# A hybrid pooling and S5 block on eight cores: readout on the quarters of the array, and gelu's output turned on TensorE

## The chip, the cores and the metric

One Trainium2 chip, eight cores, one launch. Each core computes 128 of the 1024 rows of the output; nothing is exchanged between cores. The metric is the device time in microseconds (us) of the slowest core. Two runs of the kernel before gave 849.41 and 854.5 us, median 851.95.

## What is computed

All in float32. `u_ssm` are 1024 channels in 64 groups of 16; each group drives a 64-dim complex diagonal state, forward and backward, which is read out and goes through gelu and a gated linear unit (GLU):

```
h    = rmsnorm(x, norm_g) * (1 + scale) + shift
proj = h @ in_w                               # u_pool | u_ssm | z
hs_f, hs_b = s5_scan(u_ssm, forward), s5_scan(u_ssm, backward)
y    = Re(C_f hs_f) + Re(C_b hs_b)            # "readout"
y    = gelu(y + d_skip * u_ssm)
y1, y2  = split(y @ glu_w + glu_b)
branch  = concat(pool_mix(u_pool), y1 * sigmoid(y2)) * silu(z)
x    = rmsnorm(x + gate * (branch @ out_w), final_g)
```

## The kernel before

The program is written out by hand, engine by engine, with semaphores. Tokens are cut into sub-chunks of L = 8; a core's own 128 tokens are OC = 16 sub-chunks. The 64 groups are worked in NQ = 16 quads of GQ = 4 groups; four quads make a batch (GB = 16 groups), of which there are NBAT = 4.

The last half of the program has two stages. In the **quad stage** each quad q goes round a loop over four engines. GpSimd makes a table ET; TensorE turns it (`turn_e`, L638) into the first four PSUM banks; ScalarE copies it to E (L868); TensorE multiplies E by the inputs X (`states`, L647) into the same banks; VectorE multiplies and copies out of them (`slots`, L1263 to L1269) and thereby lets `turn_e` of the next quad begin; then it sums them (L1273) and makes the readout tables F of the next quad (`readout_tables`, L1240 to L1252). At every fourth quad VectorE also makes the states H of a batch (`scan`). `strips` (L662, 24 matmuls with 16 stationary columns whose outputs go to partitions 0, 32, 64 and 96) makes the taps that a direct product needs; ScalarE copies them to `strip` (L862), and SP lays them out in Mt with eight DMAs (`lay_taps`, L427). Between these steps TensorE works at "units": pieces of the large matmuls (z, pool, and `out_w` and `glu_w` at the end), each with 1 MiB of weights that SP loads in two halves of 128 partitions (L385 and L389) into a ring, three slots in the quad stage and six in the end stage. A slot's half is loaded again once TensorE has used it.

`readout(b, first, last)` is the product with H and X: for each of the 16 groups of a batch three matmuls (L681, L682, L683). The 128x128 table (Mt or F) is stationary and the 16 sub-chunks move, so the result has 128 partitions (t, h) and 16 columns for each group, in PSUM bank 5. Batches 0, 1 and 2 are read out in the next batch's quads 1 and 2, two quads each, between `states` and `turn_e`; the last one behind the fourth unit of the end stage. `gelu` (ScalarE, L875) takes the bank to `yst`, and eight DMAs (L879) write it to `y_scr` in DRAM. For the GLU the channels must be on the partitions: SP reads `y_scr` back in one DMA (L412), ScalarE reorders it (L917), and TensorE waits for that ahead of the bias of the GLU (L613) and its eight units (L617).

The **end stage** is the ring of 24 units: `out_w` 0 to 6, `glu_w` 0 to 7, `out_w` 7 to 15 (the last four column by column, L733). What sets its order on SP is `unit_load`, called in unit order; behind the load of the third `glu_w` unit it waits until `y_scr` is stored.

Of the kernel before, what the change touches and what calls it, by code (L numbers as in the profile page):

```python
# [44 lines left out]
XRING = 7  # L45
# [5 lines left out]
def hybrid_block(nc, a, out):  # L51
# [6 lines left out]
    with es:  # L58
# [5 lines left out]
        y_scr = scratch("y_scr", [SW, L, OC])  # L64
# [119 lines left out]
        X = q4("X", [128, XRING, GQ, NC])  # L184
        Mt += [q4("Mt2", [128, GQ, L * SH])]
        dif_at = Y + 12 * ROW
# [16 lines left out]
        Mt += [q7("Mt3", [128, GQ, L * SH])]  # L203
        yst = q7("yst", [128, GB, OC])
# [11 lines left out]
        p4 = region(x_at, x_at + 4 * XRING * GQ * NC)  # L216
        yT_in = p4("yT_in", [128, SW // 128, OWN])
        yT = p4("yT", [128, SW // 128, OWN])
# [41 lines left out]

        UNIT_COST = {"pool": 4, "pool_turn": 2, "pool_mix": 4, "z": 4.5, "branch_turn": 0}
# [28 lines left out]
        Y_DMAS = 16 * L  # L290
# [18 lines left out]
        def _(sp):  # L309
# [62 lines left out]
            def unit_load(u):  # L372
                kind, i, j = UNITS[u]
                if u in TURN:
# [4 lines left out]
                    elif s >= RING3:  # L379
# [3 lines left out]
                    src = {"z": lambda: a["w_z"][i, j], "pool": lambda: a["w_pool"][pool_group(i), j],  # L383
                           "glu": lambda: a["glu_w"][i], "out": lambda: a["out_w"][i]}[kind]()
                    sp.dma_start(w3[s][:, 0:D // 2], src[:, 0:D // 2]).then_inc(sm(f"half_loaded{s}"), 16)  # L385
                    if HAD[u] is not None:

                        sp.wait_ge(sm("unit_used"), HAD[u] + 1)
                    sp.dma_start(w3[s][:, D // 2:], src[:, D // 2:]).then_inc(sm(f"unit_loaded{s}"), 16)  # L389
# [75 lines left out]
        def _(pe):  # L465
# [92 lines left out]
            def unit(u):  # L558
                kind, i, j = UNITS[u]
                if u in TURN:  # L560
                    w = w3[SLOT[u]]
                    pe.wait_ge(sm(f"half_loaded{SLOT[u]}"), 16 * (LOADS[u] + 1))

                def middle(mm):

                    mm.then_inc(sm("half_used"), 1)
                    pe.wait_ge(sm(f"unit_loaded{SLOT[u]}"), 16 * (LOADS[u] + 1))
# [39 lines left out]
                elif kind == "glu":  # L607
                    if i == 0:
                        pe.wait_ge(sm("yT_ready"), 1)
# [60 lines left out]
            def readout(b, first, last):  # L670
                if first == 0:
                    for s in range(2):
                        pe.wait_ge(sm(f"m_loaded{s}"), 16 * L * QB // 2 * (b + 1))
                    pe.wait_ge(sm("hs_ready"), b + 1)
                    if b > 0:
                        pe.wait_ge(sm("y_evicted"), b)
                for i in range(GQ * first, GQ * last):
                    q, g = QB * b + i // GQ, i % GQ
# [5 lines left out]
                    if g == GQ - 1:  # L684
                        mm.then_inc(sm("quad_read"), 1)

            turn_e(0)
            for q in range(NQ):
# [11 lines left out]
                if q + 1 < NQ:  # L700
                    turn_e(q + 1)
                strips(q)
# [3 lines left out]
            for u in range(FILL, FILL + 4):  # L706
                unit(u)
# [850 lines left out]
```

## Time and profile before

| | |
|---|---|
| median of the two runs | 851.95 us |
| time of the profiled execution | 851.53 us |
| its span, core 5, the slowest of 8 (829.2 to 849.7) | 849.7 us |
| mean granted TensorE clock of that core | 0.862 |
| TensorE matmul busy | 667.3 us, 79% |
| VectorE busy | 563.3 us, 66% |
| ScalarE busy | 198.1 us, 23% |
| GpSimd busy | 308.0 us, 36% |
| moved by DMA | 152.72 MB, mean 180 GB/s |

The profile is of one execution; times in it count from the start of the core's span. The span leaves out 1.8 us of the execution's own time. A granted clock of 1 is 2.4 GHz, 0.5 is 1.2 GHz. PE is TensorE, DVE is VectorE, ACT is ScalarE, POOL is GpSimd, SPq is the queue of SyncE, which issues most DMAs. An fp32 matmul counts as two instructions in the trace. Of the 16 DMA engines the profile shows only the mean.

### The profile page before, as it was taken

To read this page: it belongs to the slowest core of one execution; us is meant where nothing else is said; L and a number is where in the kernel's file an instruction comes from. 1 tells how busy PE (TensorE), PEld (TensorE's weight loads), DVE (VectorE), ACT (ScalarE), POOL (GpSimd) and SP (SyncE) were. 2 spreads that over 40 slices of the span, in tenths; PEclk is the share of its full clock that TensorE was granted. 3 is DMA by queue.
4 is the path that set the end of the run, shared out by engine and by line. 5 is a ranking of instruction groups with operands and counts; after the bars stand their busy time and mean duration, and the time that the engine had idled before them with its cause. 6 is when DMAs were issued, how large, how long until landed. Compare 5 with 4: busy or idle time off the path is not lost.

```text
span 849.7 us, 11005 instructions; the slowest of 8 cores (829.2 to 849.7 us)
## 1 busy us (share of the span) xinstructions
PE 667.3 (79%) x4240; PEld 455.6 (54%) x4240; DVE 563.3 (66%) x799; ACT 198.1 (23%) x359; POOL 308.0 (36%) x391
## 2 busy tenths in 40 slices
PE   1666978786799989899284919984985995999994
PEld 0111645555677768788253607743974883653441
DVE  5323759637288959988689899898989988000105
ACT  1613130403344443321211201212130131001011
POOL 1000000000125081727798887893985630000000
PEclk9985899997899999989697968897888877776997
DMA  8989687661779975134554623686377217945961
GB/s 235 336 257 277 210 270 219 218 217 19 204 210 258 271 202 131 45 109 161 137 139 128 181 89 84 157 206 194 106 193 211 81 26 187 292 134 166 338 243 49
DMA packets 108030, 152.72 MB, mean 180 GB/s; under 512 B 27717, under 2 KB 81989, under 8 KB 106057
## 3 DMA queue, kind: packets, MB, share of 16 engines
q1 hardware_dynamic: 86794, 136.82, 54.9%
q10 hardware_dynamic: 19456, 6.82, 3.7%
q0 software_dynamic: 1728, 8.39, 3.4%
q8 instruction: 33, 0.54, 0.3%
q14 instruction: 19, 0.16, 0.1%
HBM read 136.79 MB, written 11.01 MB: 174 GB/s over the span
## 4 chain that ended last, share of the span: by engine, by line
PE 50%; DVE 20%; DMA 16%; POOL 6%; SPq 3%; issue 3%; ACT 1%; DVEq 0%; ACTq 0%; POOLq 0%
DMA ada_buf<-in_ada_mod 8%; PE ps L485 6%; PE ps L486 5%; PE ps L487 5%; PE ps L627 5%; PE ps L617 4%; DMA y<-in_xT 4%; PE ps L579 3%; DVE h_lo L1103 3%; PE ps L647 3%; DMA gate_w<-in_ada_gate 2%; PE ps L589 2%; PE ps L525 2%; PE ps L638 2%; PE ps L683 2%
## 5 line engine op out<-in xcount | busy, mean ns | idle before, releaser
L485 PE MATMUL ps<-h_hi,w_hi 128*128 128x512 f32 (+1 forms) x384 | 146.8, 382 | 25.3 <-DVE h_lo L1103 23.3
L486 PE MATMUL ps<-h_lo,w_hi 128*128 128x512 f32 (+1 forms) x384 | 143.1, 373 | 0.0
L487 PE MATMUL ps<-h_hi,w_lo 128*128 128x512 f32 (+1 forms) x384 | 141.9, 369 | 0.0
L485 PEld LDWEIGHTS ps<-h_hi,w_hi 128*128 128x128 f32 x384 | 77.0, 201 | 51.1 <-DVE h_lo L1103 20.3
L638 PE MATMUL ps<-ident,ET 128*128 128x128 f32 x128 | 27.8, 389 | 75.8 <-DVEq L1271 53.4
L487 PEld LDWEIGHTS ps<-h_hi,w_lo 128*128 128x128 f32 x384 | 76.8, 200 | 12.0
L486 PEld LDWEIGHTS ps<-h_lo,w_hi 128*128 128x128 f32 x384 | 77.1, 201 | 10.9
L1103 DVE SCALAR_TENSOR_TENSOR h_lo<-y,mod,h_hi 128x1024 fp32r<-128x1024 f32 x48 | 72.8, 1517 | 0.0
L868 ACT ACTIVATE E<-ps 128x256 f32<-128x256 f32 x64 | 19.4, 391 | 202.3 <-PE ps L638 195.1
L638 PEld LDWEIGHTS ps<-ident,ET 128*128 128x128 f32 x128 | 23.0, 208 | 81.1 <-issue 56.6
L1376 POOL DMA_DIRECT2D w_raw<-in_w_ssm x8 | 4.5, 559 | 170.6 <-PE ps L487 170.4
L579 PE MATMUL ps<-w,h_own 128*128 128x512 f32 x128 | 60.0, 613 | 0.0
L525 PE MATMUL ps<-ada_buf,cs 128*2 128x256 f32 x512 | 43.2, 453 | 20.8 <-DMA ada_buf<-in_ada_mod 18.7
L1336 DVE TENSOR_TENSOR sg<-ps,sg 128x512 f32<-128x512 f32 x2 | 1.4, 688 | 85.0 <-ACT sg L921 85.0
L627 PE MATMUL ps<-w,brT 128*128 128x512 f32 x96 | 47.0, 649 | 11.0 <-ACT brT L885 9.7
L772 ACT ACTIVATE h_hi<-y,mod 128x1024 fp32r<-128x1024 f32 x48 | 54.7, 1139 | 0.0
L1273 DVE TENSOR_REDUCE sred<-TV 128x80 f32<-128x1280 f32 x32 | 46.1, 1481 | 2.3
L1461 POOL TENSOR_TENSOR ET<-TG 128x512 f32<-128x512 f32 x32 | 44.7, 1397 | 2.5
L1095 DVE TENSOR_TENSOR w_lo<-w_raw,w_hi 128x768 fp32r<-128x768 f32 x24 | 26.2, 1090 | 27.4 <-POOLq L1383 15.6
L1460 POOL TENSOR_TENSOR TG<-bq,pwe 128x512 f32<-128x512 f32 x32 | 42.7, 1336 | 0.0
L471 PE MATMUL ps<-sq,ones 128*32 128x320 f32 x128 | 19.6, 741 | 29.5 <-ACT sq L746 29.5
L647 PEld LDWEIGHTS ps<-X,E 128*128 128x128 f32 x256 | 38.5, 199 | 6.3 <-issue 6.1
(239 smaller groups left out, 1271.8 us busy)
## 6 DMA issues: line engine op xcount, KB each, us to landing
ada_buf<-in_ada_mod SPq DMA_DIRECT2D x64, 512.0 KB, 6.9
gate_w<-in_ada_gate SPq DMA_DIRECT2D x32, 512.0 KB, 8.0
w<-in_w_z SPq DMA_DIRECT2D x32, 512.0 KB, 6.2
w<-in_out_w SPq DMA_DIRECT2D x32, 512.0 KB, 10.2
y<-in_xT SPq DMA_DIRECT2D x8, 1280.0 KB, 19.2
w<-in_w_pool SPq DMA_DIRECT2D x16, 512.0 KB, 6.2
w<-in_glu_w SPq DMA_DIRECT2D x16, 512.0 KB, 9.1
w_raw<-in_w_ssm SPq DMA_DIRECT2D x48, 128.0 KB, 4.5
```

The lines of the kernel that those rows point to most:

```text
L485: pe.matmul(dst, wh, ah, start=start, stop=False, skip_group_check=True)
L486: pe.matmul(dst, wh, al, start=False, stop=False, skip_group_check=True)
L487: return pe.matmul(dst, wl, ah, start=False, stop=stop, skip_group_check=True)
L525: mm = pe.matmul(ps[32 * q:32 * q + 2, 7, ADA], cs[:, k, :], ada_buf[n % 4][:, q, :], start=k == 0, stop=k == KT - 1)
L579: mm = pe.matmul(ps[:, 7, :], h_own[:, k, :], w[:, NB * kk:NB * (kk + 1)], start=k == 0, stop=k == KT - 1)
L627: mm = pe.matmul(ps[:, n, :], brT[:, i, :], w[:, NB * n:NB * (n + 1)], start=i == 0, stop=False)
L638: mm = pe.transpose(ps[:, g, 128 * ri:128 * (ri + 1)], ET[:, q % 2, ri, g, :, :].rearrange("p t h -> p (t h)"), ident[:, :])
L647: mm = pe.matmul(ps[:, g, NC * ri:NC * (ri + 1)], E[:, q % 2, g, ri, :], X[:, s, g, :], start=True, stop=True)
L772: act.activation(h_hi[s][:, TC:], y[:, k, TC:], ACT.Identity, bias=mod[:, 1, k, 0:1]).then_inc(sm("h_hi_ready"), 1)
L1103: STT(h_lo[s][:, TC:], y[:, k, TC:], mod[:, 1, k, 0:1], hi[:, TC:], ALU.add, ALU.subtract).then_inc(sm("h_ready"), 1)
L1273: e = dve.tensor_reduce(sred[:, i, :, :].rearrange("p g s -> p (g s)"), t.rearrange("p g s c -> p (g s) c"), AX.X, ALU.add)
L1461: link(TT(ET[:, s, ri, :, :, :], t0, t1, op))
```

## The change

1. **Readout.** Operands are swapped: the 16 sub-chunks of Xo or H are stationary (16 columns) and the 128x128 table moves. The four groups of a quad write to partitions 0, 32, 64 and 96 of bank 5, term by term. The number of matmuls is the same, 192 in all.
2. **Xo.** ScalarE copies the 16 own sub-chunks of X (128x64) to a ring of eight (`keep_x`), once a quad; X itself then needs three slots instead of seven.
3. **The turn.** gelu's output `yst` stays in SBUF. TensorE turns it with 32 matmuls a batch (`turn_y`: 64 stationary columns of `yst`, 16 moving columns of the identity), ScalarE copies the result to `yT` (`y_out`). `y_scr`, its 32 stores, the load of it and the reordering go away.
4. **Places.** `turn_y` of batches 0 to 2 stands in quads 7, 11 and 15, ahead of `strips`. gelu of batch 2 moves from quad 15 to 14. The last readout stands behind the third unit of the end stage instead of the fourth; the last turn behind the fourth.
5. **Rows of glu_w.** The turn leaves channels on other partitions than the trip over DRAM did, so each half of a `glu_w` unit is loaded in two pieces of 64 partitions; a piece's source is four blocks, 64 rows apart, of 16 rows. SP's wait for `y_scr` is gone; `glu_b` is loaded ahead of the first `glu_w` unit, after a wait for the last scan.

```diff
-XRING = 7
+XRING = 3
+KEEP = 8
...
+                    rows = a["glu_w"].rearrange("k p n -> (k p) n").rearrange("(b i kk g h) n -> b kk g i h n", b=NBAT, i=QB, kk=2, g=2)
+                    for half in range(2):
...
+                        if kind == "glu":
+                            pieces = [(w3[s][64 * g:64 * (g + 1), cols], rows[i // 2, i % 2, g, :, :, cols]) for g in range(2)]
...
+                        for dst, src in pieces:
+                            sp.dma_start(dst, src).then_inc(sm(f"{'unit' if half else 'half'}_loaded{s}"), 16)
...
-                if u == FILL + 9:
-
-                    sp.wait_ge(sm("y_evicted"), NBAT)
-                    sp.dma_start(glub[:, :], a["glu_b"]).then_inc(sm("glub_loaded"), 16)
-                    sp.wait_ge(sm("y_stored"), Y_DMAS * NBAT)
-                    sp.dma_start(yT_in[:, :, :], y_scr.rearrange("(k p) t c -> p k (t c)", p=128)).then_inc(sm("y_loaded"), 16)
...
+                for n in range(first, last):
+                    q = QB * b + n
                     s = q % FRING
-                    o = ps[:, 5, OC * i:OC * (i + 1)]
-                    pe.matmul(o, Mt[i // GQ][:, g, :], X[:, q % XRING, g, NC - OC:NC], start=True, stop=False, skip_group_check=True)
-                    pe.matmul(o, F[s][:, g, 0, SH:], H[:, i, 0, :], start=False, stop=False, skip_group_check=True)
-                    mm = pe.matmul(o, F[s][:, g, 1, SH:], H[:, i, 1, :], start=False, stop=True, skip_group_check=True)
...
+                    for term in range(3):
+                        for g in range(GQ):
+                            o = ps[32 * g:32 * g + OC, 5, 128 * n:128 * (n + 1)]
+                            if term == 0:
+                                mm = pe.matmul(o, Xo[:, q % KEEP, g, :], Mt[n][:, g, :], start=True, stop=False, skip_group_check=True)
+                            else:
+                                mm = pe.matmul(o, H[:, GQ * n + g, term - 1, :], F[s][:, g, term - 1, SH:], start=False, stop=term == 2,
+                                               skip_group_check=True)
...
+            def turn_y(b):
+
+                pe.wait_ge(sm("y_evicted"), b + 1)
+                for t in range(L):
+                    for g in (0, 1, 2, 3):
+                        mm = pe.matmul(ps[64 * (g % 2):64 * (g % 2) + 64, 5, 128 * (g // 2) + OC * t:128 * (g // 2) + OC * (t + 1)],
+                                       yst[:, t, :, :].rearrange("p i h -> p (i h)"), ident[:, 32 * g:32 * g + OC], start=True, stop=True,
+                                       skip_group_check=True)
+                mm.then_inc(sm("y_turned"), 1)
...
-            for u in range(FILL, FILL + 4):
+            for u in range(FILL, FILL + 3):
                 unit(u)
             readout(NBAT - 1, 0, QB)
+            unit(FILL + 3)
+            turn_y(NBAT - 1)
```

TensorE in the end stage, the kernel before: the end of the last readout, three `out_w` units (L627; brT is their stationary operand), the bias of the GLU (L613) and its first units (L617).

```order
L681 MATMUL ps<-X_160,Mt3_177 128x16
L682 MATMUL ps<-H_170,F1_157 128x16
L683 MATMUL ps<-H_170,F1_157 128x16
L627 MATMUL ps<-w3_1_154,brT_183 128x512 x4
L627 MATMUL ps<-w3_2_155,brT_183 128x512 x4
L627 MATMUL ps<-w3_3_184,brT_183 128x512 x4
L613 MATMUL ps<-glub_191,ones_50 128x512 x4
L617 MATMUL ps<-w3_4_185,yT_188 128x512 x4
L617 MATMUL ps<-w3_5_186,yT_188 128x512 x4
```

The same place of the changed kernel: its L698 and L700 are the readout, L709 is the turn, L639 an `out_w` unit, L625 the bias and L629 a `glu_w` unit.

```order
L700 MATMUL ps<-F0_156,H_172 16x128 x8
L698 MATMUL ps<-Mt3_180,Xo_161 16x128 x4
L700 MATMUL ps<-F1_157,H_172 16x128 x8
L639 MATMUL ps<-w3_0_153,brT_185 128x512 x4
L709 MATMUL ps<-ident_49,yst_179 64x16 x32
L639 MATMUL ps<-w3_1_154,brT_185 128x512 x4
L639 MATMUL ps<-w3_2_155,brT_185 128x512 x4
L639 MATMUL ps<-w3_3_186,brT_185 128x512 x4
L625 MATMUL ps<-glub_191,ones_50 128x512 x4
L629 MATMUL ps<-w3_4_187,yT_162 128x512 x4
```

One `out_w` unit (slot w3_0) moved from ahead of the last readout to behind it, and 32 small matmuls stand between it and the next unit.

SyncE in the end stage, the kernel before: loads of the last `out_w` unit ahead of the GLU, of the first `glu_w` units, and what stands between the third and the fourth.

```order
L385 DMA w3_3_184<-in_out_w 128x1024
L389 DMA w3_3_184<-in_out_w 128x1024
L385 DMA w3_4_185<-in_glu_w 128x1024
L389 DMA w3_4_185<-in_glu_w 128x1024
L385 DMA w3_5_186<-in_glu_w 128x1024
L389 DMA w3_5_186<-in_glu_w 128x1024
L385 DMA w3_0_153<-in_glu_w 128x1024
L389 DMA w3_0_153<-in_glu_w 128x1024
L410 DMA glub_191<-in_glu_b 1x2048
L412 DMA yT_in_187<-y_scr 128x8x128
L385 DMA w3_1_154<-in_glu_w 128x1024
```

The same place of the changed kernel, to the first `out_w` unit behind the GLU.

```order
L407 DMA w3_3_186<-in_out_w 128x1024 x2
L383 DMA glub_191<-in_glu_b 1x2048
L407 DMA w3_4_187<-in_glu_w 64x1x1024 x4
L407 DMA w3_5_188<-in_glu_w 64x1x1024 x4
L407 DMA w3_0_153<-in_glu_w 64x1x1024 x4
L407 DMA w3_1_154<-in_glu_w 64x1x1024 x4
L407 DMA w3_2_155<-in_glu_w 64x1x1024 x4
L407 DMA w3_3_186<-in_glu_w 64x1x1024 x4
L407 DMA w3_4_187<-in_glu_w 64x1x1024 x4
L407 DMA w3_5_188<-in_glu_w 64x1x1024 x4
L427 DMA x_own_192<-in_x_own 128x2048
L428 DMA fg_bc_193<-in_final_g 128x2048
```

The load of `y_scr` is gone, `glu_b` stands ahead of the `glu_w` units, and each of these is four DMAs of 64 partitions instead of two of 128.

## Rows read from the trace of the kernel before

**Rows 1.** Page, head of the profiled execution.
```profile
span 849.7 us, 11005 instructions; the slowest of 8 cores (829.2 to 849.7 us)
```

**Rows 2.** Chain that ended last, from 715 us: start, us, what.
```profile
715.27 6.54 PE ps L627 x12
721.81 7.02 DMA w<-in_out_w
728.87 4.07 PE ps L627 x8
...
750.96 12.86 PE ps L627 x24
763.82 2.62 issue
766.44 7.16 PE ps L613 x8
773.60 30.71 PE ps L617 x64
804.31 3.43 PE ps L627 x8
807.78 1.11 PE ps L555 x8
...
811.17 13.93 PE ps L627 x32
825.10 13.75 PE ps L733 x32
```

**Rows 3.** Who waited for whom, VectorE, 466 to 720 us: in total, times, longest.
```profile
DVE TV L1263 <- PE ps L647: 13.8, 7, 3.7
```

**Rows 4.** Timeline, VectorE in the quad stage: start, us, instruction, idle before.
```profile
538.91 1.49 DVE L1263 TENSOR_TENSOR TV<-ps,WT 128x1280 f32<-128x1280 f32 x1 [2.05 <-PE ps L647]
...
553.54 1.49 DVE L1263 TENSOR_TENSOR TV<-ps,WT 128x1280 f32<-128x1280 f32 x1 [1.49 <-PE ps L647]
...
628.61 1.49 DVE L1263 TENSOR_TENSOR TV<-ps,WT 128x1280 f32<-128x1280 f32 x1 [2.02 <-PE ps L647]
...
689.61 0.58 DVE L1269 COPY Sown<-ps 64x128 f32<-64x128 f32 x2
...
701.85 1.23 DVE L1319 TENSOR_TENSOR zs<-zs,psc_bc 128x1024 f32<-128x1024 f32 x1 [3.46 <-ACT pds L885]
```

**Rows 5.** Timeline, TensorE: strips at either clock, turn_e of quad 15, the last readout's ends.
```profile
480.65 1.06 PE L662 MATMUL ps<-F,BZ 128*16 128x112 f32 x48
...
530.20 1.80 PE L662 MATMUL ps<-F,BZ 128*16 128x112 f32 x48
...
692.24 1.95 PE L638 MATMUL ps<-ident,ET 128*128 128x128 f32 x8
...
732.92 0.37 PE L682 MATMUL ps<-H,F 128*128 128x16 f32 x2
733.14 0.38 PE L683 MATMUL ps<-H,F 128*128 128x16 f32 x2
...
750.38 0.59 PE L683 MATMUL ps<-H,F 128*128 128x16 f32 x2
```

**Rows 6.** DMA issues: tensors, count, KB each, median us to landing.
```profile
w<-in_glu_w SPq DMA_DIRECT2D x16, 512.0 KB, 9.1
gate_row<-in_gate_bias SPq DMA_DIRECT2D x1, 8.0 KB
glub<-in_glu_b SPq DMA_DIRECT2D x1, 8.0 KB
```

**Rows 7.** Windows: busy us of five engines, granted clock, DMA share, GB/s.
```profile
728.00:732.00 4.00, 3.13 (x7) 1.47 (x8) 0.00 (x0) 0.00 (x0) 0.00 (x0) 0.86 0.98 341
732.00:735.00 3.00, 3.00 (x24) 2.52 (x22) 0.00 (x0) 0.00 (x0) 0.00 (x0) 1.00 1.06 367
811.00:825.00 14.00, 14.00 (x35) 6.25 (x34) 0.00 (x0) 1.13 (x3) 0.00 (x0) 1.00 0.74 288
```

More of the change, by code:

```diff
@@ L259, in hybrid_block, with load_count @@
             LOADS[u], HAD[u] = len(users), users[-1] if users else None
+        def load_count(u):
+            return 16 * sum(2 if UNITS[v][0] == "glu" else 1 for v in WEIGHTED if v <= u and SLOT[v] == SLOT[u])
         UNIT_COST = {"pool": 4, "pool_turn": 2, "pool_mix": 4, "z": 4.5, "branch_turn": 0}
@@ L382, in unit_load @@
                         sp.wait_ge(sm("et_ready"), NQ)
[L383 to L389, printed above, removed]
+                    rows = a["glu_w"].rearrange("k p n -> (k p) n").rearrange("(b i kk g h) n -> b kk g i h n", b=NBAT, i=QB, kk=2, g=2)
+                    for half in range(2):
+                        cols = slice(D // 2 * half, D // 2 * (half + 1))
+                        if half == 1 and HAD[u] is not None:
+                            sp.wait_ge(sm("unit_used"), HAD[u] + 1)
+                        if kind == "glu":
+                            pieces = [(w3[s][64 * g:64 * (g + 1), cols], rows[i // 2, i % 2, g, :, :, cols]) for g in range(2)]
+                        elif kind == "pool":
+                            pieces = [(w3[s][:, cols], a["w_pool"][pool_group(i), j][:, cols])]
+                        else:
+                            pieces = [(w3[s][:, cols], (a["w_z"][i, j] if kind == "z" else a["out_w"][i])[:, cols])]
+                        for dst, src in pieces:
+                            sp.dma_start(dst, src).then_inc(sm(f"{'unit' if half else 'half'}_loaded{s}"), 16)
                 if u == POOL0 - 2:
@@ L701, in _ @@
                     turn_e(q + 1)
+                if q % QB == QB - 1 and q > QB:
+                    turn_y(q // QB - 1)
                 strips(q)
@@ L730, in _ @@
                     if n in (0, 2):
-                        pe.wait_ge(sm(f"{'half' if n == 0 else 'unit'}_loaded{SLOT[u]}"), 16 * (LOADS[u] + 1))
+                        pe.wait_ge(sm(f"{'half' if n == 0 else 'unit'}_loaded{SLOT[u]}"), load_count(u))
                     i = UNITS[u][1]
@@ L869, in e_evict, with keep_x @@
                 e.then_inc(sm("e_evicted"), 1)
+            def keep_x(q):
+                act.wait_ge(sm(f"x_quad{q % XRING}"), 16 * (q // XRING + 1))
+                if q >= KEEP:
+                    act.wait_ge(sm("quad_read"), q - KEEP + 1)
+                act.activation(Xo[:, q % KEEP, :, :], X[:, q % XRING, :, NC - OC:NC], ACT.Copy).then_inc(sm("x_kept"), 1)
             def gelu(b):
@@ L873, in gelu, with y_out @@
                 if b > 0:
[L874 to L879 removed]
+                    act.wait_ge(sm("y_turned"), b)
+                act.activation(yst[:, :, :, :], ps[:, 5, :].rearrange("p (i t h) -> p t i h", i=QB, t=L), ACT.Gelu_apprx_tanh).then_inc(sm("y_evicted"), 1)
+            def y_out(b):
+                act.wait_ge(sm("y_turned"), b + 1)
+                act.activation(yT[:, 2 * b:2 * b + 2, :].rearrange("p k (c t) -> p k t c", t=L),
+                               ps[:, 5, 0:2 * OWN].rearrange("p (k t c) -> p k t c", k=2, t=L), ACT.Copy).then_inc(sm("yT_ready"), 1)
             def pair_out(dst, sem, units):
@@ L905, in _ @@
                     e_evict(q + 1)
+                if q % QB == QB - 1 and q > QB:
+                    y_out(q // QB - 1)
+                keep_x(q)
                 strip_evict(q)
```

49 lines of the change are left out of this document (22 added, 27 removed).

## The prediction

> **What bounds the kernel now.** I read the page's chain first, then the chain from 715 us, the waits and timelines of VectorE and TensorE in the quad stage, and last the DMA views. The span is 849.7 us [rows 1]; the profiled execution took 851.53, 1.83 more, and the median of the runs is 851.95, so sums against this execution stand for the median within half a microsecond. The change touches two stages.
>
> In the quad stage VectorE is nearly full: from 466 to 720 us it waited for `states` only 13.8 us, in 7 places [rows 3]. The reader is to see that three of these waits follow a quad in which TensorE did a readout: 2.05, 1.49 and 2.02 us [rows 4]. The fourth such place is the last quad: `slots` has read its banks at 689.61 + 0.58 = 690.19 [rows 4], but `turn_e` begins at 692.24, behind the readout [rows 5]; VectorE then waits 3.46 us for what comes after it [rows 4].
>
> The end stage is TensorE's from 715.27 on [rows 2]: units, 12 + 8 instructions until 732.9, the last readout until about 751, three units (12.86), a gap of 2.62 in which `y_scr` comes back, the bias 7.16, the GLU's eight units 30.71, then units without a gap until 825.10 + 13.75 = 838.85, and 10.85 us of VectorE, ScalarE and the store to 849.7. A unit at full clock is 3.43 us (804.31), so the three behind the readout lost 12.86 - 10.29 = 2.6 to the half clock, and the bias, which would be a unit's work, 3.7. The last readout's 48 matmuls take 18.2 us (732.8 to 751.0): 0.22 us each first, and 0.43 at the end, where the starts lie that far apart; the two ends show it [rows 5]: 0.38 and 0.59 with their overlap of 0.16.
>
> **The change part by part.** *Readout.* 12 matmuls of 128 moving columns a quad, on quarters. The nearest row is `strips`, 24 matmuls of 80 columns on average on the same quarters: 1920 columns in 1.06 us at full clock, 1.80 at half [rows 5]. So a quad is 1536/1920 of that, 0.85 to 1.44 us, in place of 12 x 0.22 = 2.7 to 5.2. If the quarters did not overlap, a matmul of 128 columns would be a quarter of one of 512, which is a unit's fourth: 3.43/16 = 0.21 us, and there would be no gain. I take 0.85 to 1.44; the batch is 3.4 to 5.8.
>
> *Quad stage.* Each readout of two quads shrinks by some 3.6 us. That removes the three waits: 2.05 + 1.49 + 2.02 = 5.56. VectorE is late next: its own tables fill the rest, which is why I count no more. In the last quad `turn_e` starts 692.24 - 690.19 = 2.05 earlier. Sum 7.6 us. Bounds: 9.0 if all of the 3.46 goes; and since GpSimd, released earlier, will meet VectorE's tables at other moments, I allow 3 lost.
>
> *turn_y* in quads 7, 11, 15: 32 matmuls, 64 stationary columns. Nearest is the old readout's 0.22 to 0.43 us at 128 stationary columns, so at most 7 to 14 us; at `strips`' rate 1.4. I take half of 0.22 each, 3.5, with the clock falling 5. In quads 7 and 11 VectorE has a whole `scan` to do before it takes the next quad, and `strips`, a unit and `states` behind the turn have that long; in quad 15 it stands ahead of `strips`, whose copy waits for `lay_taps` of quad 13, issued only behind the load of `out_w` 0. Without that cover it would cost its own length. `keep_x` and `y_out` go to ScalarE, which is 23% busy; queued behind `y_out` are `keep_x` and the strip's copy. Nothing.
>
> *End stage, TensorE alone.* three units 11.7 (12 instructions in 6.54, the other 12 at full clock 5.1), readout 4.5, unit 3.4, turn 5, three units 10.3, bias and GLU 33 (37.9 now, 9 x 3.43 = 30.9 at full clock; with no gap ahead of the bias I take a value between), unit 3.4, turns 3.4, last units 27.7: 102.4. Now it is 838.85 - 715.27 = 123.6. So TensorE alone would save 21.2; the trip over DRAM and the wait for the fourth unit's weights are in that.
>
> *End stage, the weights.* Here I expect the saving to be lost, and more. Every large load of the kernel before has 128 rows as its outermost dimension. A piece of `glu_w` now has four blocks of 16 rows as the outermost dimension of its source. The size of a four-engine load isn't in the trace; I bound it from what an engine moves. 341 GB/s at a share of 0.98 is 21.7 GB/s for a busy engine, 367 at 1.06 is 21.6, and 288 at 0.74 is 24.3 [rows 7]. Four engines leave memory the least loaded, so I take 24.3: 97 GB/s, 1.05 MB in 10.8 us for a unit that TensorE does in 3.43. At 21.6 it is 12.1.
>
> The sum, in the times of this trace. The fourth `out_w` unit's first half is there at 728.87 [rows 2]; 3.5 units behind it (3.7 MB) at 354 GB/s take 10.4: 739.3. Then 8 x 10.8 = 86.4: 825.7. `x_own`, `fg_bc` and `out_w` 7 stand in the same queue; each has 65.5 KB for each of the four engines, 2.7 us, 8.1 in all: 833.8. TensorE's last half unit at half clock, 3.4 (it starved, so the clock is low): 837.2. Turns as now (807.78 to 811.17), 3.4: 840.6. The last eight units, 13.93 + 13.75: 868.3; the weights come at 2.7 to 3.0 us a unit, so they don't hold it. Half clock at the start, as behind the readout now, 2.5: 870.8. Now TensorE ends at 838.85: +32. With the quad stage 7.6 earlier, everything moves by that: 849.7 + 32.0 - 7.6 + 1.83 = **875.9 us**, I say 876. TensorE's own savings in the end stage (21.2) don't enter: it waits for weights with some 40 us in hand, so neither the readout's nor the turn's cost matters there.
>
> The Trainium skill (DMA: Bandwidth & Descriptors, Queues, rings and completion order, on how many engines) says that a DMA runs on the largest number of engines up to 16 that divides the slowest dimension of both sides; for 64 rows against four blocks that is 4, and the same lowest four each time. By that rule, the mechanism above holds; no row of this trace shows it at size. The same page's SBUF fabric ceiling of 435 GB/s over 16 engines would give 27.2 GB/s for one, 9.6 us a unit and by an estimate 866 us in all.
>
> **The rivals.**
>
> A, *the load is spread over all sixteen engines*, in whatever shape, and the change gives what it intends: 851.5 - 21.2 - 7.6 = 822.7, say 823. For it: small transfers of 16 partitions in this kernel show nothing odd. Against it: the two rows without landing. If the two pieces of a half fell on different engines, eight would carry 194 GB/s, 5.4 us a unit, and the time would be about 830, also here.
>
> B, *four engines, and they also get in each other's way* at what they write to, since each writes 16 neighbouring partitions instead of its share of all: at half the rate a unit is 21.6 us, 86 more for the eight and 8 for what queues behind, some 970. Anything between is possible; it passes 890 from 12.6 us a unit. For it: nothing in the rows; against: the share of 1.06 shows engines at work at once without loss.
>
> C, *within 2%*: four engines, but a unit takes 9.9 us or less: 869 and below, to 850. It decides from there, or from 10.1 if the quad stage gives 9.0.
>
> D, *quarters don't overlap, or the turn costs 14 us*: under the weights' wait it changes nothing, and in A it costs up to 20 us, 823 to 843.
>
> **How the numbers follow.** My forecast is 0.69, of which C takes 0.16; A (with D) 0.17; B 0.14. The likeliest case's own range is 867 to 892 (9.9 us a unit and a quad stage of 9.0; 12.3 and 3). The range reaches up toward B, to 925, where the unit takes some 17 us, and down to 850, which leaves out A. A measurement of this kernel can tell about 2%, 17 us: faster than 835 is A, 0.17; slower than 869 is the rest of the forecast with B, 0.67; between them 0.16.
>
> **What would show it.** Right: in the profile after, `w<-in_glu_w` lands after tens of microseconds; DMA shares near 0.25 with 90 to 105 GB/s while TensorE waits ahead of each `glu_w` unit, about 10.8 us from one to the next; readouts of two quads in under 3 us; waits of VectorE at quads 6, 7, 11 gone; the last readout 3.4 to 5.8 us. Wrong: `glu_w` units 3.4 us apart with a DMA share over 0.8 (A); units over 13 us apart (B); VectorE's waits as they were, which would say that TensorE's readout was not what held it.

## The result, and the profile after

The changed kernel takes 885.36 us (median of 12 runs, 881.26 to 895.03), the kernel before beside it 849.37 (10 runs, 845.21 to 854.5): 1.041 of before, 95% interval 1.0376 to 1.0439. It is 4% slower. The forecast was 876.

The profiled execution took 886.46 us. Head of the page after, and the `glu_w` line of its DMA issues, to be laid beside [rows 1] and [rows 6]:

```profile
span 884.6 us, 11532 instructions; the slowest of 8 cores (876.6 to 884.6 us)
...
w<-in_glu_w SPq DMA_DIRECT2D x32, 256.0 KB
```

The loads of `glu_w` are now 32 pieces of 256 KB, and the view gives them no landing time, as it gave none to the two transfers with 4 rows and 1 row before. (It gives none now to the other loads of the ring `w` either, 128 rows each, which count on the same semaphores; so a missing landing time does not say by itself which of them runs on few engines.) The chain that ended last, from the first `out_w` unit (core 1; start, us, what), answers to [rows 2]:

```profile
711.05 13.18 PE ps L639 x24
...
731.92 2.25 PE ps L709 x64
734.18 9.34 PE ps L639 x20
743.56 2.98 SPq L407
746.59 17.77 DMA w<-in_glu_w
764.40 2.00 PE ps L629 x4
766.61 17.77 DMA w<-in_glu_w
...
807.87 26.18 DMA w<-in_out_w
834.09 5.40 PE ps L639 x8
...
842.66 15.08 PE ps L639 x32
857.74 15.36 PE ps L763 x32
```

Up to 743 us it runs over TensorE and is ahead of the chain of before. Then it leaves TensorE and runs over DMAs until 834: three times 17.77 us from the issue of a `glu_w` piece to the unit that waited for it, then 26.18 for `out_w` 7. TensorE ahead of the last halves of `glu_w` (timeline: start, us, instruction, idle before):

```profile
799.44 1.98 PE L629 MATMUL ps<-w,yT 128*128 128x512 f32 x4 [1.50 <-DMA w<-in_glu_w]
804.45 3.61 PE L629 MATMUL ps<-w,yT 128*128 128x512 f32 x4 [3.02 <-DMA w<-in_glu_w]
810.06 2.72 PE L629 MATMUL ps<-w,yT 128*128 128x512 f32 x4 [2.00 <-DMA w<-in_glu_w]
819.25 3.78 PE L629 MATMUL ps<-w,yT 128*128 128x512 f32 x4 [6.47 <-DMA w<-in_glu_w]
828.12 3.72 PE L629 MATMUL ps<-w,yT 128*128 128x512 f32 x4 [5.09 <-DMA w<-in_glu_w]
834.09 5.40 PE L639 MATMUL ps<-w,brT 128*128 128x512 f32 x8 [2.25 <-DMA w<-in_out_w]
```

Eleven halves start 5.0 us apart, from 754.39 to 804.45: a unit takes 10.0 us, 105 GB/s, 26.2 for each of four engines. The next starts come 5.6, 9.2 and 8.9 us apart. In windows (busy of five engines, granted clock, DMA share, GB/s), beside [rows 7]:

```profile
750.00:770.00 20.00, 11.97 (x20) 3.90 (x20) 0.00 (x0) 0.00 (x0) 0.00 (x0) 0.84 0.26 105
...
804.45:828.12 23.67, 10.11 (x12) 3.01 (x12) 0.00 (x0) 0.00 (x0) 0.00 (x0) 0.57 0.91 226
```

A share of 0.26 is four of sixteen engines. From 804 on, when `x_own` (issued at 803.62) and what follows it are under way, nearly all engines are busy, yet `glu_w` comes slower.

The readouts after, those of quads 5 and 6 and the turn of the last batch (timeline of TensorE), beside [rows 5]:

```profile
523.31 0.41 PE L698 MATMUL ps<-Mt,Xo 128*16 128x128 f32 x8
523.54 0.62 PE L700 MATMUL ps<-F,H 128*16 128x128 f32 x16
...
731.86 2.32 PE L709 MATMUL ps<-ident,yst 128*64 128x16 f32 x64
```

A quad's readout takes 0.66 us at full clock (the next one starts at 523.97), and 0.82 in the end stage at a mean clock of 0.81 (3.3 for the batch); the turn takes 2.3 in the end stage and 2.04 in quad 15. VectorE in the quad stage, its waits from 466 to 720 us (in total, times, longest) and the timeline at three of the quads, beside [rows 3] and [rows 4]:

```profile
DVE TV L1301 <- PE ps L659: 12.9, 4, 5.7
```
```profile
537.45 1.49 DVE L1301 TENSOR_TENSOR TV<-ps,WT 128x1280 f32<-128x1280 f32 x1
...
552.62 1.49 DVE L1301 TENSOR_TENSOR TV<-ps,WT 128x1280 f32<-128x1280 f32 x1
...
627.20 1.49 DVE L1301 TENSOR_TENSOR TV<-ps,WT 128x1280 f32<-128x1280 f32 x1
```

The three waits of [rows 4] are gone and four are left, but the sum has hardly fallen: the longest is 5.7 us now and was 3.7.

To compare many kernels I cut each core's profiled execution at four instants: the starts of the first and the last `slots`, of the first `out_w` unit, and of the GLU's bias. In the table stand medians over the cores. Some executions of any of these kernels run in a slower state, with the granted clock of several cores at 0.79 to 0.85 (in two of the three sets of experiments most did, those of the kernel before too), so a time below is the median of all executions, a ratio goes by those outside that state, and a stage from such a profile is given with its clock, or for its cores at 0.86 or more where the text says so.

| us | quad stage | to first `out_w` unit | to the bias | to the end |
|---|---|---|---|---|
| before | 278.2 | 9.0 | 48.1 | 81.3 |
| changed | 275.8 | 9.7 | 33.5 | 139.0 |
| change in us | -2.4 | +0.7 | -14.6 | +57.7 |

So the change gained 14.6 us ahead of the bias and 2.4 in the quad stage, and lost 57.7 behind it, where `glu_w` comes.

### The profile page after: what moved, and what is told of

Its sections match the earlier page's. It is cut to its first block, busy times and chain, and to the rows that moved or that the text cites. A ratio compares the mean times of both kernels' runs of the same rounds, so it can differ in the third digit from the quotient of the medians.

```text
span 884.6 us, 11532 instructions; the slowest of 8 cores (876.6 to 884.6 us)
## 1 busy us (share of the span) xinstructions
PE 655.5 (74%) x4496; PEld 427.5 (48%) x4496; DVE 559.4 (63%) x799; ACT 201.1 (23%) x378; POOL 307.7 (35%) x391
## 4 chain that ended last, share of the span: by engine, by line
PE 35%; DVE 27%; DMA 22%; POOL 8%; issue 3%; SPq 3%; ACT 1%; DVEq 0%; POOLq 0%; ACTq 0%
DMA ada_buf<-in_ada_mod 7%; DMA w<-in_glu_w 6%; PE ps L497 6%; PE ps L639 5%; PE ps L498 5%; PE ps L499 5%; DMA y<-in_xT 3%; DMA w<-in_out_w 3%; DVE sred L1311 3%; DVE TV L1288 3%; PE ps L537 2%; DVE TV L1289 2%; DVE TV L1301 2%; DVE F L1290 2%; DVE TV L1302 2%
## 5 line engine op out<-in xcount | busy, mean ns | idle before, releaser
L497 PEld LDWEIGHTS ps<-h_hi,w_hi 128*128 128x128 f32 x384 | 78.0, 203 | 49.7 <-DVE h_lo L1141 19.2
L650 PE MATMUL ps<-ident,ET 128*128 128x128 f32 x128 | 25.7, 367 | 93.7 <-DVEq L1309 69.3
L629 PE MATMUL ps<-w,yT 128*128 128x512 f32 x64 | 47.1, 879 | 36.0 <-DMA w<-in_glu_w 36.0
L1141 DVE SCALAR_TENSOR_TENSOR h_lo<-y,mod,h_hi 128x1024 fp32r<-128x1024 f32 x48 | 69.7, 1452 | 0.0
L650 PEld LDWEIGHTS ps<-ident,ET 128*128 128x128 f32 x128 | 20.4, 189 | 100.4 <-issue 73.6
L537 PE MATMUL ps<-ada_buf,cs 128*2 128x256 f32 x512 | 40.9, 438 | 21.4 <-DMA ada_buf<-in_ada_mod 19.5
L639 PE MATMUL ps<-w,brT 128*128 128x512 f32 x96 | 49.3, 675 | 9.1 <-ACT brT L923 6.9
L629 PEld LDWEIGHTS ps<-w,yT 128*128 128x128 f32 x64 | 14.9, 255 | 67.4 <-DMA w<-in_glu_w 53.7
L1133 DVE TENSOR_TENSOR w_lo<-w_raw,w_hi 128x768 fp32r<-128x768 f32 x24 | 26.0, 1082 | 25.6 <-POOLq L1421 15.3
```

Of the source, the lines that this page charges most:

```text
L497: pe.matmul(dst, wh, ah, start=start, stop=False, skip_group_check=True)
L537: mm = pe.matmul(ps[32 * q:32 * q + 2, 7, ADA], cs[:, k, :], ada_buf[n % 4][:, q, :], start=k == 0, stop=k == KT - 1)
L629: mm = pe.matmul(ps[:, 4 + n, :], yT[:, i, :], w[:, NB * n:NB * (n + 1)], start=False, stop=i == 7)
L639: mm = pe.matmul(ps[:, n, :], brT[:, i, :], w[:, NB * n:NB * (n + 1)], start=i == 0, stop=False)
L650: mm = pe.transpose(ps[:, g, 128 * ri:128 * (ri + 1)], ET[:, q % 2, ri, g, :, :].rearrange("p t h -> p (t h)"), ident[:, :])
L1141: STT(h_lo[s][:, TC:], y[:, k, TC:], mod[:, 1, k, 0:1], hi[:, TC:], ALU.add, ALU.subtract).then_inc(sm("h_ready"), 1)
```

## The experiments

**The blocks of glu_w.** The first set lets nothing but the shape of `glu_w`'s transfers vary. First the changed kernel with the rows stored in the order in which they are wanted, one piece of 128 rows for each half:

```diff
-                            pieces = [(w3[s][64 * g:64 * (g + 1), cols], rows[i // 2, i % 2, g, :, :, cols]) for g in range(2)]
+                            pieces = [(w3[s][:, cols], a["glu_w"][i][:, cols])]
...
-    shared["glu_w"] = c(i["glu_w"][0].reshape(8, 128, 2 * SW))
+    shared["glu_w"] = c(i["glu_w"][0].reshape(4, 4, 2, 2, 16, 2 * SW).transpose(0, 2, 3, 1, 4, 5).reshape(8, 128, 2 * SW))
```

> The changed kernel with glu_w laid out in DRAM in the order in which the turned channels stand, so that a half is one load of 128 contiguous rows again; nothing else differs. My theory (four of sixteen engines carry glu_w because the source's outermost dimension has four blocks): glu_w units 3.4 to 3.7 us apart, DMA share over 0.8 in the GLU, no waits of TensorE for w<-in_glu_w; time 822 to 832 us, against 885 of the changed kernel, so 0.965 to 0.98 of the kernel before. Rival (the readout or the turn made it slower, or the glu_w rows are only part of it): 860 us or more. The quad stage stays as in the changed kernel, 275.8 us from the first to the last slots.

It took 825.65 us, 0.972 of before (0.9641 to 0.9798). The GLU in its timeline (core 1), its page line, and a window:

```profile
747.63 29.43 PE L628 MATMUL ps<-w,yT 128*128 128x512 f32 x64
776.89 3.60 PE L638 MATMUL ps<-w,brT 128*128 128x512 f32 x8
```
```profile
w<-in_glu_w SPq DMA_DIRECT2D x16, 512.0 KB, 17.1
```
```profile
745.00:775.00 30.00, 30.00 (x67) 12.99 (x66) 0.00 (x0) 0.00 (x0) 0.00 (x0) 0.94 0.99 318
```

The eight units stand without a gap, 3.68 us each, at 318 GB/s. The whole loss is the shape of this load; without it the change gains 2.8%. (One piece of 128 rows replaces two of 64 here; what that is worth by itself is asked below.)

The other way round, the kernel before with nothing changed but `glu_w` in pieces of four blocks:

```diff
+                        if kind == "glu":
+                            rows = src.rearrange("(q g h) n -> g q h n", q=4, g=2)
+                            pieces = [(w3[s][64 * g:64 * (g + 1), cols], rows[g, :, :, cols]) for g in range(2)]
...
+    shared["glu_w"] = c(i["glu_w"][0].reshape(8, 2, 4, 16, 2 * SW).transpose(0, 2, 1, 3, 4).reshape(8, 128, 2 * SW))
```

> The kernel before with only its glu_w loads cut like those of the change: two pieces of 64 partitions a half, each from four blocks of 16 rows (laid out in DRAM so that the same data land). My theory: the halves land 5.0 us apart as in the changed kernel, so the GLU takes some 80 us instead of 38 from the same start; the stream of glu_w can start no earlier than about 739 and ends at 819 or later, and the time is 880 to 895 us. Rival (the cut of the loads costs little by itself and the new order of the end stage does it): under 865 us.

892.57 us, 1.051 of before (1.0395 to 1.062). Here `y` still goes over memory, and its chain (core 6) shows what else the four engines do:

```profile
757.35 14.42 DMA y_scr<-yst
771.78 3.97 DMA yT_in<-y_scr
...
798.05 2.30 SPq L400
```

From the last of the small stores to its landing 14.42 us pass. In the kernel before, `y_scr` is read back 1.35 us behind the issue of that store (755.75 and 757.10). That the four busy engines hold the small transfers up would explain it; no run separates it. The third row is SyncE, which takes 2.3 us to issue one piece.

Then eight blocks of 8 rows, and two blocks of 32, at the same bytes and pieces (the rows stored so that the same ones arrive):

```diff
+                    rows = a["glu_w"].rearrange("k (q g h) n -> k g q h n", q=8, g=2)
```

> The changed kernel, but a piece's source has eight blocks of 8 rows instead of four of 16 (same data, same partitions, same number of DMAs and of 4 KB rows). If the number of blocks sets the number of engines: eight engines, halves of glu_w 2.5 us apart or limited by memory, units 5.0 us apart or as TensorE needs them, time 825 to 850. If what costs is that a piece spans 64 partitions, or that its rows are scattered: as the changed kernel, 885.

843.47 us, 0.994 of before (0.9904 to 0.9971). Its `glu_w` halves in the timeline (core 0), and a window:

```profile
765.18 1.98 PE L629 MATMUL ps<-w,yT 128*128 128x512 f32 x4 [0.52 <-DMA w<-in_glu_w]
767.67 1.98 PE L629 MATMUL ps<-w,yT 128*128 128x512 f32 x4 [0.51 <-DMA w<-in_glu_w]
770.98 1.98 PE L629 MATMUL ps<-w,yT 128*128 128x512 f32 x4 [1.32 <-DMA w<-in_glu_w]
775.29 1.98 PE L629 MATMUL ps<-w,yT 128*128 128x512 f32 x4 [2.33 <-DMA w<-in_glu_w]
```
```profile
750.00:770.00 20.00, 18.11 (x41) 7.01 (x39) 0.00 (x0) 0.00 (x0) 0.00 (x0) 1.00 0.55 214
```

> The changed kernel, but a piece's source has two blocks of 32 rows. If the number of blocks sets the number of engines: two engines, halves 10 us apart, units 20 us, 80 us more than the changed kernel: 960 to 970. If scattered rows cost: less scattered, so at or under 885.

960.26 us (one run, beside 848.37 of before). A window, and two halves of its timeline (core 5):

```profile
760.00:800.00 40.00, 14.21 (x16) 4.69 (x16) 0.00 (x0) 0.00 (x0) 0.00 (x0) 0.66 0.13 52
```
```profile
816.43 3.78 PE L629 MATMUL ps<-w,yT 128*128 128x512 f32 x4 [6.22 <-DMA w<-in_glu_w]
826.44 3.78 PE L629 MATMUL ps<-w,yT 128*128 128x512 f32 x4 [6.22 <-DMA w<-in_glu_w]
```

Halves come 2.5, 5.0 and 10.0 us apart with 8, 4 and 2 blocks, at shares of 0.55, 0.26 and 0.13: as many engines as blocks, each at 26.2 GB/s. What the forecast took as a condition ("if a transfer is dealt out by its outermost dimension") is shown. The Trainium skill's rule (DMA: Bandwidth & Descriptors, section Why a DMA increments its semaphore by 16 and not by 1: the largest number up to 16 that divides the slowest dimension on both sides) gives 8, 4 and 2 for them; these runs agree with it. Four engines carried 105 GB/s; by an estimate from the SBUF fabric ceiling of 435 GB/s in the same page of the Trainium skill (section Specifications), spread evenly over sixteen, they could carry 109.

Last, whether the two pieces for each half cost something by themselves: 64 rows one behind the other, still two pieces.

```diff
-                            pieces = [(w3[s][64 * g:64 * (g + 1), cols], rows[i // 2, i % 2, g, :, :, cols]) for g in range(2)]
+                            pieces = [(w3[s][64 * g:64 * (g + 1), cols], a["glu_w"][i][64 * g:64 * (g + 1), cols]) for g in range(2)]
```

> The changed kernel, with glu_w laid out in memory in the order in which the turn leaves the channels, so that each of the two pieces of a half is 64 rows one behind the other; pieces, queue and bytes are as in the changed kernel. If the number of outermost blocks sets how many DMA engines work, a glu_w unit is no longer waited for, as with 128 rows in one piece: 822 to 832 us, GLU units 3.4 to 3.7 us apart. Rival: two pieces for each half cost something by themselves (more issues on SyncE, 64 instead of 128 partitions for each): 835 us or more.

845.37 us, 0.978 of before (0.9669 to 0.9881). That is above the expected 822 to 832, but the kernel before took 869.78 in this set, so the time can't decide. The trace decides part: on core 7, at a clock of 0.86, the GLU's 64 instructions take 29.43 us without a gap, the same as with one piece, so the waits hang on blocks and not on pieces.

```profile
744.98 29.43 PE L628 MATMUL ps<-w,yT 128*128 128x512 f32 x64
```

The page gives these pieces a landing time again, 14.8 us, as it did with 128 rows in one piece. Core 7 takes 82.0 us from the bias to the end, against 80.4; whether two pieces cost these 1.6 us or the clock does (0.86 against 0.88) is open.

**Why the last halves took 9 us.** SyncE waits behind the last `glu_w` unit until it has landed, and loads `x_own` and `fg_bc` later:

```diff
                 if u == FILL + 14:
                     sp.wait_ge(sm("branch_ready"), 1)
+                    sp.wait_ge(sm(f"unit_loaded{SLOT[u]}"), load_count(u))
+                if u == FILL + 20:
                     sp.dma_start(x_own[:, :], a["x_own"]).then_inc(sm("end_loaded"), 16)
```

> The changed kernel; SyncE waits behind its last glu_w unit until that unit has landed, before it loads out_w 7 and the ones behind it, and x_own and fg_bc move to the end of the loads. In the changed kernel the halves of glu_w come 5.0 us apart while they are alone and 9.3, 9.2 and 8.9 us apart at last, where x_own, fg_bc and out_w 7 are under way on all engines. If these share engines or memory with the four, all sixteen halves now come 5.0 us apart: the GLU ends 12 to 13 us earlier, out_w 7 and 8 are then waited for 3 to 6 us: 876 to 881 us. Rival: the last units are slow for another reason (the ring's slots come free late, the clock): halves still 9 us apart at last, and 886 to 892 us.

881.14 us, 1.010 of before in a set where that ran at 877.99 (1.0062 to 1.0131); the granted clock was 0.82 to 0.83 on all cores of the profile, so what follows goes by the spacing and the stage, not by the time. (The spacing that the expectation gives for the changed kernel's first long interval, 9.3, was a misreading: it is 5.6.) Its last halves (core 3):

```profile
807.02 3.35 PE L631 MATMUL ps<-w,yT 128*128 128x512 f32 x4 [2.62 <-DMA w<-in_glu_w]
812.02 3.78 PE L631 MATMUL ps<-w,yT 128*128 128x512 f32 x4 [1.65 <-DMA w<-in_glu_w]
817.02 3.78 PE L631 MATMUL ps<-w,yT 128*128 128x512 f32 x4 [1.22 <-DMA w<-in_glu_w]
823.26 5.67 PE L641 MATMUL ps<-w,brT 128*128 128x512 f32 x8 [2.47 <-DMA w<-in_out_w]
```

5.0 us to the last. From the bias to the end it takes 130.2 us against 139.0, 8.8 less, at a lower clock. So it is the other loads that slowed the last halves. How they do it is an estimate, but the bytes fit: in the changed kernel's window from 804.45 to 828.12, 226 GB/s are 5.35 MB; 1.57 of them are three halves of `glu_w`, all on four engines, and the other 3.78, if spread evenly over sixteen, put 0.24 on each. A busy engine of the four so carried 0.39 + 0.24 = 0.63 MB in 23.67 us, 26.6 GB/s, its usual rate. (Memory as a whole was not the limit: with 128 rows it gave 318 GB/s.) Eight blocks show the same: 2.5 us apart until 767.67, and 4.3 apart once `x_own` is issued there, at 765.84.

**The quad stage.** The forecast gave 7.6 us to the short readouts; the stage gained 2.4. In the kernel before, the readouts of batches 0 to 2 alone are shortened, by leaving out their two products with H:

```diff
+                    if not (b < NBAT - 1):
                         pe.matmul(o, F[s][:, g, 0, SH:], H[:, i, 0, :], start=False, stop=False, skip_group_check=True)
                         mm = pe.matmul(o, F[s][:, g, 1, SH:], H[:, i, 1, :], start=False, stop=True, skip_group_check=True)
```

> The kernel before; the readouts of batches 0 to 2 keep the product with X and leave out both products with H (32 of 48 matmuls a batch), so each readout of two quads takes a third; the tables F are still made, and the last readout is whole. The forecast said that 7.6 us of the quad stage hang on the length of these readouts. If so, the stage from the first slots to the last goes from 278.2 (median over cores) to 270 to 271 us, and the time to 841 to 843. Rival: VectorE and GpSimd fill the time that the waits leave, as the changed kernel suggests (stage 275.8): stage 275 to 276.5 and 846 to 848 us. Second rival: the turns and copies of the changed kernel ate the rest there; then this run shows more than the changed kernel did, about 272.

852.29 us, 0.985 (0.9675 to 1.003), too wide to say anything. The stage lengths say it: 275.5 us over all cores (275.3 on the two at 0.87), nearly the changed kernel's 275.8, and what the first rival of the expectation said. So neither `turn_y` nor `keep_x`, which this kernel does not have, ate a gain there. The steps from one quad's `slots` to the next (start to start, median of eight cores) show where it went:

| us, step to quad | 6 | 7 | 8 | 9 | 10 | 11 | 12 | 13 | 14 | 15 |
|---|---|---|---|---|---|---|---|---|---|---|
| before | 19.7 | 14.7 | 27.2 | 13.4 | 17.7 | 16.7 | 27.3 | 13.4 | 17.3 | 17.5 |
| changed | 17.5 | 15.1 | 28.0 | 13.9 | 17.3 | 15.1 | 27.9 | 14.0 | 17.1 | 15.3 |
| before, short readouts | 17.3 | 15.1 | 27.9 | 14.3 | 17.2 | 15.1 | 27.9 | 14.1 | 16.9 | 14.8 |

Single steps are to be read with care. In the kernel before, the step to quad 6 is 19.7 us on six cores; on the other two it is 18.0 and 18.1, and the step to quad 7 is longer there, 16.2 instead of 14.7. The kernel before with four blocks of `glu_w`, whose quad stage is the same, has 18.1 and 16.2 as its medians. Two steps together are steadier. The three kernels with long readouts before the end stage (before, before with four blocks, before with the last readout short) stand against the eleven with short ones:

| us, two steps, to quads | 6 and 7 | 8 and 9 | 10 and 11 | 12 and 13 | 14 and 15 |
|---|---|---|---|---|---|
| three kernels with long readouts | 34.4 | 40.7 to 40.8 | 34.3 to 34.4 | 40.7 to 40.8 | 33.3 to 34.9 |
| eleven kernels with short readouts | 31.6 to 32.5 | 41.3 to 42.9 | 31.4 to 32.3 | 41.1 to 42.8 | 31.7 to 32.9 |

The pairs with a forecast saving gain, in the changed kernel against before, 1.9, 2.1 and 2.6 us, where the forecast had 3.54 (2.05 + 1.49), 2.02 and 2.05. Quads 8 and 9, and 12 and 13, give back 1.4 and 1.7. (Another 1.2 us lies in quads 1 to 5, ahead of any changed readout, nearly all at quad 3, whose median is 17.0 to 19.2 in kernels that don't differ there.) So the wait of quad 7 was hardly a saving, and about half of what the readouts gave was lost again in the steps that hold the scans (to quads 8 and 12) and the ones behind them. That GpSimd and VectorE then slow each other is what I had allowed for; no run shows it.

**The last readout, alone.** The same cut for the last batch only:

```diff
+                    if not (b == NBAT - 1):
```

> The kernel before; only the last readout leaves out its products with H (32 of 48 matmuls), so its 18.2 us become some 6. If the end stage is one chain through TensorE, the whole difference of 12 us comes off the time: 835 to 839 us. Rival: the weights of the units behind it, or the trip of y over memory, are late next: TensorE waits there, and the time falls by 3 to 8 us, to 841 to 846.

873.69 us beside 869.78, and a ratio of 0.994 (0.9855 to 1.0027): no change that stands clear of the noise, where 835 to 846 had been expected. Its trace (core 0, clock 0.87) says why:

```profile
727.37 4.49 PE L681 MATMUL ps<-X,Mt 128*128 128x16 f32 x32
731.70 13.06 PE L627 MATMUL ps<-w,brT 128*128 128x512 f32 x24
755.26 7.16 PE L613 MATMUL ps<-glub,ones 1*128 1x512 f32 x8 [10.50 <-issue]
```

The readout takes 4.5 us instead of 18.2, and the gap ahead of the bias grows from 2.62 [rows 2] to 10.50. The trip of `y` over memory takes 23.4 us here from the readout's end to the bias, and took 15.5 in the kernel before: the issue of its eight stores alone went from 4.34 to 8.86. So the trip was late next, as the rival had it, and by more than that expected; why it took longer here is open. On the six cores at 0.87 the stage to the bias is 44.7 us against 48.1, and the rest 82.7 against 81.3.

**The turn's worth and the readout's.** The counterpart, on the best kernel (below): with the turn on TensorE, the last readout is done five times.

```diff
-                    for term in range(3):
+                    for term in 5 * [0, 1, 2] if b == NBAT - 1 else range(3):
```

> The kernel of e7_again, but the last readout does its 48 matmuls five times (the same values each time), so it takes some 16.5 us instead of 3.3, near the 18.2 of the kernel before. If, with the turn on TensorE, the length of this readout counts in full, the time is 13 us above the base: 830 to 833 us. The kernel before with the short readout gained some 3 of 13.7 us, since the trip of y over memory came in its place; if something else than the trip stood in its place there (weights), it stands here too, and the time rises by 3 to 8 us only: 821 to 826.

852.12 us, 0.973 (0.9635 to 0.9832); the same kernel with the short readout took 838.14 in that set, 14.0 less (its expectation said 13). On core 6 (clock 0.885) the readout begins at 711.41 and ends at 731.36, 19.95 us, more than I expected, because the engine also stands twice in "issue" for 1.3 and 3.3 us within it, and the end, from 727.7 on, runs at half clock, 1.28 us a quad:

```profile
723.11 3.33 issue
726.44 0.63 PE ps L699 x16
```

So it is 17.2 us longer than the 2.75 of the base, and on the four cores at 0.88 the stage from the first unit to the bias is 48.1 against 31.0, 17.1 more. It counts in full. Each of the two parts needs the other: a short readout without the turn gains 3.4 us ahead of the bias (44.7 against 48.1), the turn with a readout as long as this one gains nothing (48.1), and both together gain 17.

**Turns and taps.** A wait that the change had not caused is the 6.88 us of TensorE for `brT` ahead of the first `out_w` unit (9.73 in the kernel before). ScalarE's last strip copy waits for taps that SyncE lays only behind the load of `out_w` 0. On the 128-row kernel, loads of the end stage are kept behind those taps:

```diff
-                while ahead < FILL_BEFORE[q + 1] + RING3:
+                while ahead < (FILL_BEFORE[q + 1] + RING3 if q == NQ - 1 else min(FILL_BEFORE[q + 1] + RING3, FILL)):
```

> The changed kernel with glu_w in 128 rows one behind the other, and on SyncE the loads of the first end-stage units out_w 0 and 1 moved behind the lay_taps of quads 13 and 14 (a load in that place waits for the states of quad 15, and the taps stood behind it). In the run without the move ScalarE's strip copy waits 6.83 us for these taps, and TensorE 8.09 us for brT behind it. If that is the cause, the strip copy starts at once, out_w 0 begins some 6 us earlier, and the time is 817 to 821 us against 825.65. Rival: TensorE then waits for the weights of out_w 0 or 1, or for the readout's taps of quad 15, instead: 823 to 827 us.

835.64 us (817.71 to 841.99; before 869.78). The profiled execution, at 0.86 to 0.89 on all cores, took 817.71. TensorE's start of the end stage (core 1):

```profile
704.53 4.00 PE L638 MATMUL ps<-w,brT 128*128 128x512 f32 x8 [1.55 <-ACT brT L922]
709.95 7.17 PE L638 MATMUL ps<-w,brT 128*128 128x512 f32 x16 [1.42 <-DMA w<-in_out_w]
```

From the last `slots` to the first unit it is 4.9 us instead of 9.6, and 1.42 are given back to the weights. It was run again:

> The same kernel as e7_taps_first, for its time beside an undisturbed kernel before and as the base of the next two: 817 to 820 us, 0.962 to 0.968 of the kernel before. Rival: its gain over the 128-row kernel (0.972) isn't there: 0.970 or more.

838.14 us, 0.961 of before beside it (0.9483 to 0.9745), not the 817 to 820 expected. The interval is wide, and reaches that of the 128-row kernel; both are well below 1. Both versions beat the kernel before and the changed one. That this one also beats the 128-row kernel is not shown by the times; it rests on the 4.7 us of the stage.

Then seven eighths of the turns of batches 0 to 2 are left out of it:

```diff
-                for t in range(L):
+                for t in range(L if b == NBAT - 1 else 1):
```

> The kernel of e7_again, but the turns of batches 0 to 2 do only 4 of their 32 matmuls (7 of 8 are left out; the last batch's turn is whole). The forecast said that the turns of quads 7 and 11 are hidden by VectorE's scan, and the one of quad 15 only by the taps that SyncE lays late; the base has taken that cover away. So: stage from the first slots to the last as in the base (275.6), first out_w unit and the time 1.5 to 2 us earlier than in the base, 816 to 818 us. Rival: the turns hold up the quad stage too: stage 271 to 273, 812 to 815 us. Second rival: the last turn is hidden behind something else (the taps of quad 15, weights): no change.

835.47 us (819.44 to 837.43), too near the base's 838.14 to tell. The quad stage is 276.0 against 275.2 in its base, so the turns of quads 7 and 11 are free. The first `out_w` unit comes 3.6 us behind the last `slots` instead of 4.9 in the first run of the base (4.3 on the two cores at 0.88 of its second run, 5.2 over all eight), and the stage to the bias is 31.6 instead of 31.0. So the turn of quad 15 costs some 1 us once its cover is gone, and part of that seems to be lost again ahead of the bias; neither stands clear of the spread.

The stages of all kernels in which only the end stage is in question:

| us | first unit | to the bias | to the end |
|---|---|---|---|
| before | 9.0 | 48.1 | 81.3 |
| 128 rows in one piece | 9.6 | 31.6 | 80.4 |
| the same, taps first | 4.9 | 31.0 | 80.0 |
| 8 blocks | 9.6 | 31.8 | 98.9 |
| 4 blocks (the changed kernel) | 9.7 | 33.5 | 139.0 |
| 4 blocks, other loads apart (clock 0.82) | 10.0 | 37.7 | 130.2 |
| before, 4 blocks | 8.7 | 62.6 | 111.3 |

## Why the prediction held, and where it was off

*The mechanism.* Four engines for `glu_w`, a share near 0.25, 90 to 105 GB/s, TensorE waiting ahead of each unit, its own savings lost behind it: shown by the trace and by the runs with 2, 4, 8 blocks and 128 rows. Rival A is what the 128-row kernel is: it was to take 823 and takes 825.65, but that is partly luck, since it is 22.7 us less than the kernel before in its set (848.37) and A had 28.8. Eight engines were to give about 830 and gave 843.47. The forecast had not reckoned with what the other loads do to the few: the last five halves took 20.9 us (767.67 to 788.58) instead of 12.5, which is 8.4 of the 13.5. Rival B did not come: the four engines kept 26.2 GB/s each, and by the estimate above 26.6 at the end. C did not either, and D has nothing for it: 12 matmuls of a quad take 0.66 us, where quarters that don't overlap would take 12 x 0.21, and the turn takes 2.3 us. One sign of the forecast can't be read where it was to be seen: the DMA view has no landing times for `glu_w`; the chain gives 17.77 us from an issue to its use.

*The size.* Counted from the first `out_w` unit's start in the profiled execution of each, the terms miss by amounts that partly cancel:

- That unit's own start: forecast at 707.7 (715.27 - 7.6), measured 711.05, +3.4. The term of 7.6 was mis-sized: the pairs of quads gained 6.6 and gave 3.1 back. By the medians of the table 1.6 are left up to the first unit (2.4 less, then 0.7 more); of the two profiled cores the one after entered the stage 2.4 us earlier, so here the miss looks smaller than the 6.0 it is.
- The last half of `glu_w`: forecast 24.0 + 86.4 = 110.4 behind the first unit, measured 828.12 - 711.05 = 117.1, +6.7. Three misses stand in it. The stream began later: counted back at 5.0 us a half from 754.39 at 739.4, 28.4 behind the first unit instead of 24.0, +4.4; why is open. A unit takes 10.0 us, not 10.8, since an engine among few ran at 26.2 GB/s, above the 24.3 taken from [rows 7]: -6.4. And the last three halves took 23.7 us instead of 15.0, +8.7. That is the step that failed: the sum put `x_own`, `fg_bc` and `out_w` 7 *behind* `glu_w` in the queue, 8.1 us, but they ran beside its last halves and slowed them, as the run with the loads apart shows.
- From there to the end of `out_w` 7 on TensorE: forecast 8.1 + 3.4 = 11.5, measured 839.5 - 828.1 = 11.4. Two misses cancel: the weights were there sooner (6.0 us), but the whole unit was still to be done then (5.40 us), not a half. (If the forecast's "last half unit" is read as that of `glu_w`, its sum has no TensorE work for `out_w` 7 at all; the total is the same.)
- The turns and the last eight units: forecast 3.4 + 27.7 + 2.5 = 33.6, measured 873.1 - 839.5 = 33.6, at a clock of 0.9.
- The tail, 11.5 against 10.85: +0.65.

Together 3.4 + 6.7 - 0.1 + 0.65 = 10.6 us, the distance from 875.9 to the profiled 886.46. That it is no more is in part luck: without the faster engines it would be 17.

*TensorE's part, hidden under the wait.* The last readout was to take 3.4 to 5.8 us and takes 3.3, and 2.75 at full clock in the 128-row kernels; a quad at half clock takes 1.28 against the forecast's 1.44. `turn_y` was to take 3.5 to 5 and takes 2.0 to 2.3. Both were dearer in the forecast since its nearest rows were of other shapes.

## What to carry to other kernels

When a change makes a load's source strided, look at the outermost dimension of both of its sides before anything else: what it saves in work may be lost in the number of engines. Lay such weights out once, in the order in which they are used. Two waits in parallel (a long readout and a trip over memory) must go together: shortening the readout alone gained 3.4 of some 14 us ahead of the bias, and nothing measurable in all. And a load on few engines shares them with what is issued behind it: count those bytes into its own time, not behind it.

## What the runs showed of the hardware

- Loads on few engines were slowed by the loads on all sixteen that were issued behind them: halves of 5.0 us became 9.2 and 8.9 (four engines), those of 2.5 became 4.3 to 4.6 (eight). Held apart they stayed at 5.0. The slowing is about what the bytes come to that the others put on the few, if spread evenly (0.24 beside 0.39 MB on each).
- Issuing takes longer while a slow load is under way. In the changed kernel SyncE was busy issuing the 32 pieces for 78.12 us, 2.4 each, and with two blocks for 152.44, 4.8 each; with 64 rows one behind the other it was 31.82, 1.0 each. The first two are close to the time in which the engines carry a piece (2.5 and 5.0 us), so a slow load also delays every issue behind it: `x_own` was issued at 803.62 in the changed kernel and at 878.36 with two blocks.

```profile
725.46 78.12 SPq L407 DMA_DIRECT2D w<-in_glu_w  x32
803.62 2.96 SPq L427 DMA_DIRECT2D x_own<-in_x_own  x1
```
